# A depthwise convolution inside a mixer loop: four taps of 32 channels per product, and the preparation moved into the loop's own block

## The edit

The gated tokens are laid out anew: 8 groups of 32 channels, and on the partitions four copies of a group, each shifted by one more tap. One product takes four taps of 32 channels (128 rows of weights, 32 columns), so that a tile has 64 products; the four groups of a channel block write to the four quarters of the output's partitions, one after the other. The copies are made by 32 transfers from GpSimd's queue for the prompt and 32 for the samples, and GpSimd copies each tile's window of 158 tokens into a buffer before the products read it. The setup block is gone: its work stands in the loop's block, masks and gating on GpSimd, loads on the sync queue, the state's turning around the first tile. The first tile's convolution is done whole at its end, the samples' convolution within the first sample tile, and the stores of the shift states are issued by GpSimd. The diff, cut:

```diff
-        conv_made, conv_taken = [ctx.enter_context(nc.semaphore("rw_" + x)) for x in ("sample_conv_made", "sample_conv_taken")]
-
-        setup = nc.Block()
-        with ExitStack() as conv_ctx, setup:
-            conv = conv_inputs(nc, ident, t, cv, pb[0:2], conv_ctx)
-            setup.tensor(conv["tensor"])
-            setup.scalar(conv["scalar"])
-            setup.vector(conv["vector"])
...
-                pool.wait_ge(conv["parameters"], 16 * 5)
-                for b in range(CONV_B):
-                    for j in range(CONV_W):
-                        pool.tensor_scalar(cv["diag"][:, b, j, :], ident, cv["w"][:, b, j:j + 1], None, ALU.mult)
-
+        conv_made = ctx.enter_context(nc.semaphore("rw_sample_conv_made"))
+
+        conv = conv_inputs(nc, ident, t, cv, pb[0:2], ctx)
+        N_PAR, N_CONST = 14, 38
...
             load(0)
+            with nc.allow_non_contiguous_dma(reason="parameters by channel"):
+                loads = ((mu[:, :], t["mu_shift"].rearrange("(b p) -> p b", p=P)), (w0[:, :], t["w0"].partition_broadcast(P)),
+                         (chp[:, 0, :], t["a0"].rearrange("(b p) -> p b", p=P)), (chp[:, 1, :], t["k_k"].rearrange("(b p) -> p b", p=P)),
+                         (chp[:, 2, :], t["k_a"].rearrange("(b p) -> p b", p=P)), (lora[0:32, :], t["w_lora"]), (lora[32:64, :], t["a_lora"]),
+                         (lora[64:128, :], t["g_lora"]), (ln_g[:, :], t["lnx_g"].partition_broadcast(P)), (ln_b[:, :], t["lnx_b"].partition_broadcast(P)))
+                for dst, src in loads:
+                    sp.dma_start(dst, src).then_inc(par, 16)
+                sp.wait_ge(const, 1)
+                for h in range(H):
+                    sp.dma_start(rk_w[64 * (h % 2):64 * (h % 2) + 64, h // 2, h:h + 1], t["r_k"][h, :].unsqueeze(1)).then_inc(par, 16)
+            conv["sync"](sp)
             sp.wait_ge(*main["vec"].at("zs", 0))
             load(P)
+            conv["sync_weights"](sp)
...
+            assert n == N_CONST
+            conv["gpsimd"](pool)
+            with nc.allow_non_contiguous_dma(reason="states by channel"):
+                pool.dma_start(t["shift_p"].rearrange("o (b p) -> b p o", p=P), t["zT"][0:7, :, SEQ:SEQ + 1]).then_inc(shift_st, 16)
+                for b in range(7):
+                    pool.dma_start(t["shift_s"][:, b * P:(b + 1) * P].rearrange("j p -> p j"),
+                                   t["zT"][b, :, SEQ + 1:NT + 1].rearrange("p (j s) -> p j s", s=DEC_SEQ)[:, :, DEC_SEQ - 1]).then_inc(shift_st, 16)
+            pool.wait_ge(*main["pe"].at("conv", 0))
+            conv["window"](pool, P)
+            conv["gpsimd_store"](pool)
+            with pool.Fori(2, TILES) as i:
+                wait_loop(pool, passed, *main["pe"].at("conv", i - 1))
+                conv["window"](pool, i * P)
...
-                taps = iter(() if g["sample"] else [(b, j) for b in range(CONV_B) for j in range(CONV_W)])
+                taps = iter(() if g["sample"] and taps_of != "sample" else [(CONV_K * b + g, q) for b in range(CONV_B) for q in range(CONV_Q) for g in range(CONV_K)])
+
+                def convolve(n):
+
+                    mm = None
+                    for k, q in itertools.islice(taps, n):
+                        p0, b = CONV_C * (k % CONV_K), k // CONV_K
+                        if g["sample"]:
+                            mm = mul(bank(4)[p0:p0 + CONV_C, b * TS:(b + 1) * TS].rearrange("p (s t) -> p s t", t=DEC_SEQ), cv["diag"][:, k, q, :], cv["us"][:, k, :, CONV_K * q:CONV_K * q + DEC_SEQ], q == 0, q == CONV_Q - 1)
+                        else:
+                            mm = mul(bank(4)[p0:p0 + CONV_C, b * P:(b + 1) * P], cv["diag"][:, k, q, :], cv["window"][:, k, CONV_K * q:CONV_K * q + P], q == 0, q == CONV_Q - 1)
+                    return mm
 
                 def conv(n):
 
-                    mm = None
-                    for b, j in itertools.islice(taps, n):
-                        mm = mul(bank(4)[:, b * P:(b + 1) * P], cv["diag"][:, b, j, :], cv["up"][:, b, bass.ds(i * P + j, P)], j == 0, j == CONV_W - 1)
-                    return mm
+                    return None if taps_of == "late" else convolve(n)
...
+                    if taps_of != "late":
+                        pe.wait_ge(*conv_window.at("window", i))
                     pe.sem_inc(pe_passed, 1)
                 conv(2)
...
-                mm = conv(CONV_B * CONV_W)
-                if mm is not None:
+                if taps_of == "late":
+                    conv_ready(pe)
+                mm = convolve(CONV_G * CONV_Q)
+                if g["sample"]:
+                    if mm is not None:
+                        mm.then_inc(conv_made, 1)
+                else:
                     mm.then_inc(*s.step("conv"))
 
-            for b in range(CONV_B):
-                for j in range(CONV_W):
-                    mm = pe.matmul(bank(4)[:, b * TS:(b + 1) * TS].rearrange("p (s t) -> p s t", t=DEC_SEQ), cv["diag"][:, b, j, :], cv["us"][:, b, :, j:j + DEC_SEQ],
-                                   start=j == 0, stop=j == CONV_W - 1, skip_group_check=True)
-            mm.then_inc(conv_made, 1)
-            pe.wait_ge(conv_taken, 1)
+            conv_ready, conv_window = conv["ready"], conv["window_made"]
+            pe.wait_ge(par, 16 * N_PAR)
+            pe.wait_ge(const, N_CONST)
             keys_and_lora(main, 0)
             decays(main, 0)
-            body(main, 0, False, True)
+            conv["tensor_in"](pe)
+            body(main, 0, False, True, "late")
+            conv["tensor_out"](pe)
...
+            conv["sample_ready"](pe)
             keys_and_lora(samp, 0)
             decays(samp, 0)
-            body(samp, 0, False, True)
+            body(samp, 0, False, True, "sample")
...
-            act.wait_ge(conv_made, 1)
-            for b in range(CONV_B):
-                op = act.activation(cv["c"][:, b, SEQ:NT], bank(4)[:, b * TS:(b + 1) * TS], ACT.Identity, bias=cv["par"][:, 0, b:b + 1])
-            op.then_inc(conv_taken, 1)
-            act.activation(warm[:, :], eps[:, :], ACT.Sigmoid)
+            act.wait_ge(par, 16 * N_PAR)
+            act.wait_ge(const, N_CONST)
             front(main, 0)
-            body(main, 0, False, True)
+            conv["scalar_in"](act)
+            body(main, 0, False, True, True)
+            conv["scalar_out"](act)
...
+CONV_K = 4
+CONV_C = P // CONV_K
+CONV_G = CONV_B * CONV_K
+CONV_Q = (CONV_W + CONV_K - 1) // CONV_K
+
+
 def conv_buffers(nc, ctx):
 
 
     sb = lambda name, shape: ctx.enter_context(nc.sbuf_tensor("cv_" + name, shape, F32))
     pad = CONV_W - 1
-    return dict(up=sb("up", [P, CONV_B, pad + SEQ]), us=sb("us", [P, CONV_B, DEC_BATCH, pad + DEC_SEQ]), c=sb("c", [P, CONV_B, NT]),
-                w=sb("w", [P, CONV_B, CONV_W]), par=sb("par", [P, 3, CONV_B]), diag=sb("diag", [P, CONV_B, CONV_W, P]))
+    return dict(rows=sb("up", [P, CONV_G * (pad + SEQ)]), us=sb("us", [P, CONV_G, DEC_BATCH, pad + DEC_SEQ]), c=sb("c", [P, CONV_B, NT]),
+                w=sb("w", [P, CONV_G, CONV_Q]), par=sb("par", [P, 3, CONV_B]), diag=sb("diag", [P, CONV_G, CONV_Q, CONV_C]),
+                window=sb("window", [P, CONV_G, pad + P]))
...
+    def sync_weights(sp):
         with nc.allow_non_contiguous_dma(reason="parameters by channel"):
-            for b in range(CB):
-                sp.dma_start(w[:, b, :], t["conv_w"][:, b * P:(b + 1) * P].rearrange("w p -> p w")).then_inc(par_ld, 16)
+            sp.wait_ge(*pool_s.at("w", 0))
+            for k in range(CONV_K):
+                n = (CW + CONV_K - 1 - k) // CONV_K
+                for g in range(CONV_G):
+                    sp.dma_start(w[k * CONV_C:(k + 1) * CONV_C, g, 0:n], t["conv_w"][k:CW:CONV_K, g * CONV_C:(g + 1) * CONV_C].rearrange("w p -> p w")).then_inc(par_ld, 16)
...
+            pool.wait_ge(*act_s.at(f"sig{b}", 0))
+            pool.tensor_tensor(us[:, b, :, PAD:], z[:, b, SEQ:NT].rearrange("p (s t) -> p s t", t=DEC_SEQ), gate(b)[:, SEQ:NT].rearrange("p (s t) -> p s t", t=DEC_SEQ), ALU.mult)
+            pool.tensor_tensor(z[:, b, 0:SEQ], z[:, b, 0:SEQ], gate(b)[:, 0:SEQ], ALU.mult).then_inc(*pool_s.step(f"u{b}"))
+        for b in range(CB):
+            pool.wait_ge(*pool_s.at(f"u{b}", 0))
+        pool.memset(up[:, :, 0:PAD], 0.0)
+        pool.memset(up[:, :, PAD + SEQ - CONV_K + 1:PAD + SEQ], 0.0).then_inc(*pool_s.step("up"))
+        pool.wait_ge(*pool_s.at("up", 0))
+        for b in range(CB):
+            for g in range(CONV_K * b, CONV_K * b + CONV_K):
+                rows, _ = quarters(g)
+                for k in range(CONV_K):
+                    pool.dma_start(up[k * CONV_C:(k + 1) * CONV_C, g, PAD - k:PAD - k + SEQ], z[rows, b, 0:SEQ]).then_inc(up_st, 16)
+        pool.wait_ge(par_ld, 16 * PARS)
+        for g in range(CONV_G):
+            mm = pool.tensor_tensor(cv["diag"][:, g, :, :], two[:, :].unsqueeze(1).to_broadcast([P, CONV_Q, CONV_C]), w[:, g, :].unsqueeze(2).to_broadcast([P, CONV_Q, CONV_C]), ALU.mult)
```

(158 more changed lines are left out.)

59 lines of the change are left out of this document (removed).

## The computation

```python
def conformer_conv_mix(z_glu, conv0, W, i):
    u = z_glu[..., :C_CONV] * jax.nn.sigmoid(z_glu[..., C_CONV:])      # C_CONV = 256
    u_pad = jnp.concatenate([conv0, u], axis=1)
    c = causal_dwconv(u_pad, W['conv_w'][i], W['conv_b'][i])           # width 31, one filter per channel
    c = layernorm(c, W['conv_ln_g'][i], W['conv_ln_b'][i], CONV_LN_EPS)
    return jax.nn.silu(c), u_pad[:, -(CONV_W - 1):]

def _wkv7_step(S, inp):                                                # the recurrence of the other mixer
    rt, wt, kt, vt, at, bt = inp
    sa = jnp.einsum('bhvk,bhk->bhv', S, at)
    S = S * wt[:, :, None, :] + sa[..., None] * bt[:, :, None, :] + vt[..., None] * kt[:, :, None, :]
    return S, jnp.einsum('bhvk,bhk->bhv', S, rt)
```

## Baseline

| | before |
|---|---|
| median of 3 runs | 5214.45 us (5211.48 to 5216.57) |
| the profiled execution's own time | 5207.9 us |
| span of the profiled execution | 5206.1 us |
| TensorE busy over the span | 4239.2 us (81%) |
| VectorE, ScalarE, GpSimd busy over the span | 2523.2, 1947.1, 378.8 us |
| convolution products of the loop (1984 instructions) | first start at 822.3 us, last at 1490.7 us |
| weight load and product of one such instruction | 192 ns and 275 ns, overlapping its neighbours |

### Its profile

The page is one execution under the profiler, slowest core; times in us unless marked ns, Lnnn a source line. Parts: engine busy times, 40 slices in busy tenths (PEclk is TensorE's granted clock), DMA queues, the critical chain, the costliest instruction groups (busy, mean ns, idle before and its releaser), DMA issues. The chain is left out here.

```text
span 5206.1 us, 69803 instructions
## 1 busy us (share of the span) xinstructions
PE 4239.2 (81%) x26052; PEld 3569.9 (69%) x26052; DVE 2523.2 (48%) x5187; ACT 1947.1 (37%) x3342; POOL 378.8 (7%) x579
## 2 busy tenths in 40 slices
PE   7768849999977378656754478799999998999999
PEld 7667838888866145433431247699999998878787
DVE  4889825777755456788615623332222222122233
ACT  3667732333332367577644333221111111011143
POOL 1111140000000011000020000000000000000000
PEclk9889968999988579777887689899999999999999
DMA  5342340000000311000032116522121123534221
GB/s 189 104 137 67 95 71 13 17 14 14 10 9 6 88 44 37 13 3 4 5 116 86 66 67 206 160 55 50 49 50 47 36 50 101 173 131 141 91 74 58
DMA packets 339287, 357.09 MB, mean 69 GB/s; under 512 B 146651, under 2 KB 288777, under 8 KB 332681
## 3 DMA queue, kind: packets, MB, share of 16 engines
q1 hardware_dynamic: 292665, 180.43, 12.8%
q0 software_dynamic: 46416, 173.92, 9.9%
HBM read 233.22 MB, written 122.19 MB: 68 GB/s over the span
## 5 line engine op out<-in xcount | busy, mean ns | idle before, releaser
L1097 PE MATMUL fu_ps<-fu_h_hi,fu_w_lo 128*128 128x424 f32 (+1 forms) x1760 | 624.6, 355 | 34.2 <-DVE fu_h_lo L1155 31.4
L1098 PE MATMUL fu_ps<-fu_h_lo,fu_w_hi 128*128 128x424 f32 (+1 forms) x1760 | 623.6, 354 | 0.0
L1099 PE MATMUL fu_ps<-fu_h_hi,fu_w_hi 128*128 128x424 f32 (+1 forms) x1760 | 623.6, 354 | 0.0
L1338 PE MATMUL fd_ps<-fd_w_lo,fd_a_hi 128*128 128x512 f32 (+1 forms) x1088 | 427.8, 393 | 23.1 <-DVE fd_w_lo L1469 19.0
L1339 PE MATMUL fd_ps<-fd_w_hi,fd_a_lo 128*128 128x512 f32 (+1 forms) x1088 | 425.8, 391 | 0.0
L1340 PE MATMUL fd_ps<-fd_w_hi,fd_a_hi 128*128 128x512 f32 (+1 forms) x1088 | 425.6, 391 | 0.0
L1097 PEld LDWEIGHTS fu_ps<-fu_h_hi,fu_w_lo 128*128 128x128 f32 x1760 | 332.6, 189 | 41.4 <-issue 35.8
L1098 PEld LDWEIGHTS fu_ps<-fu_h_lo,fu_w_hi 128*128 128x128 f32 x1760 | 332.7, 189 | 5.7
L1099 PEld LDWEIGHTS fu_ps<-fu_h_hi,fu_w_hi 128*128 128x128 f32 x1760 | 332.6, 189 | 5.7
L1128 ACT ACTIVATE fu_gpre<-fu_ps 128x424 f32<-128x424 f32 (+1 forms) x110 | 56.2, 514 | 680.2 <-PE fu_ps L1099 680.2
L3018 PE MATMUL ap_ps<-ident,ap_lg 128*128 128x128 f32 x1088 | 195.8, 329 | 114.4 <-ACT ap_lg L3097 73.7
(11 more groups left out here) (595 smaller groups left out, 9125.2 us busy)
## 6 DMA issues: line engine op xcount, KB each, us to landing
fd_x<-x SPq DMA_DIRECT2D x48, 512.0 KB, 4.7
aT<-fu_gate POOLq DMA_DIRECT2D x22, 1056.0 KB, 7.8
fu_w_raw<-in_ffn_up SPq DMA_DIRECT2D x44, 512.0 KB, 5.4
fd_a<-aT SPq DMA_DIRECT2D x32, 704.0 KB, 4.8
x<-fd_x POOLq DMA_DIRECT2D x32, 512.0 KB, 3.0
fd_w_raw<-in_ffn_down SPq DMA_DIRECT2D x10, 1024.0 KB, 12.1
zT<-pi_zc POOLq DMA_DIRECT2D x44, 212.0 KB, 2.2
za<-pi_za POOLq DMA_DIRECT2D x16, 546.0 KB, 3.1
```

The costliest lines, as they stand in the source:

```text
L1097: pe.matmul(out, wl, hh, start=(k == 0), stop=False)
L1098: pe.matmul(out, wh, hl, start=False, stop=False)
L1099: mm = pe.matmul(out, wh, hh, start=False, stop=(k == KD - 1))
L1338: pe.matmul(out, a_hi[:, s, k, 0:n], w_lo[:, k, cols], start=first, stop=False)
```

## Timing with the edit

The edit saved 1.2% of the run time.

The changed kernel takes 5150.4 us (median of 4 runs, 5148.9 to 5153.0) against 5213.1 us: ratio 0.9879, 95% interval 0.9862 to 0.9896, 62.7 us less. The profiled execution took 5151.1 us, its span is 5149.5 us (before 5206.1).

The account below looks back on a forecast made before the run. The prediction took TensorE to bound the mixer loop, busy 402 of 420 us. From 5213.1 us it took 55 us in the loop and 0 to 10 us at the start, giving 5155 us, range 5110 to 5205.

Parts of the forecast that it names:

- Two terms: Mixer loop: 3.7 us per tile over 15 tiles, 55 us; start: a gain of 0 to 10 us.
- The step on what the start gives back: Start: first tile can begin some 60 us earlier, waits return nearly all, leaving a gain of 0 to 10 us.
- The step on the loop: Mixer loop, tile's end: 2.2 to about 6 us won per tile, 3.7 taken, 55 us over 15 tiles.
- its lower bound: Tile's end: VectorE's wait for the next tile's first product falls, so at least 2.2 us per tile are won.
- The overlap of the column quarters: Products on column quarters overlap: 0.03 to 0.05 us each, 4 to 6 us per tile, 8 to 10 less on TensorE.
- The rival named in the forecast: Quarters don't overlap, tile stays 41.9 us, GpSimd's queue holds second tile's window 25 us longer: 5240 us; slower 0.09.

## Review

### Why the prediction was right, and why for half the wrong reasons

The time forecast was 5155 us and the kernel took 5150.4 us. But the forecast took 55 us from the loop and at most 10 from the start, and the trace shows 21 us from the loop and 35 from the start. Two terms were mis-sized in opposite directions, and that their errors cancelled is luck.

**Main cause: the first tile runs beside the preparation.** Before, the loop began only after the setup block and the samples' convolution. After, the first tile's products of rw_X and rw_XT start 70.8 us earlier, counted from the start of the mixer's work, and at the end of the second tile 35.0 us are left. Of the 70.8 us, some 55.8 are VectorE's earlier begin of the first tile (12.5 us after the start instead of 68.3), and 18.5 a shorter wait for TensorE, from which the samples' convolution of 26.7 us was moved to the first sample tile; 4.4 are lost again ahead of these products, where VectorE's shift takes 5.55 us instead of 1.16 beside GpSimd's gating. With the first tile held until the preparation was in place, the kernel took 5202.9 us, so that 9.8 of the 62.7 us of gain were left, and its second tile ended 7.7 us later than in the kernel before the change, although the samples' convolution stayed moved. That hold also waited for the rows of the samples, up to 19 us that the first tile doesn't need, so the price of the missing overlap lies between some 33 and 52 us (an estimate, 52.5 less 19). Cheaper diagonals (4.6 instead of 39.9 us) and quicker stores (6.1 instead of 22.7 us of issue) did not make the preparation shorter: in the changed kernel the first window waited 21.7 us, after all else was done, for the 32 transfers of the shifted rows.

**The step on what the start gives back failed.** The forecast had the first tile some 60 us earlier and expected nearly all of that to be returned by waits for the rows and for GpSimd's queue. The waits were named rightly and are in the trace, 11.3 us for the first window and 14.8 for the second, and VectorE lost 3.2 us more beside GpSimd's gating behind the first products (one instruction of 3.84 us, 0.69 otherwise). That is 29.3 of the 35.8 us returned; the rest is spread, 2.2 us of it on turning the states between the two tiles. What was returned is half of the 70.8 and not nearly all. GpSimd issued its 32 sample transfers in 17.95 us and the seven shift stores in 6.10. With the second window copied ahead of them the kernel took 5140.4 us, 10 us less than the changed kernel.

**The step on the loop failed at its lower bound.** The overlap of the column quarters came as forecast: 60 instructions in 1.94 us, 0.032 us each, where 0.03 to 0.05 was estimated. With the same products in an order that keeps them on one quarter they took 0.092 us each, so it is the order that counts and not the narrower weights (whether adding to one place of PSUM in a row has a part in it was not tested apart). The kernel in that order took 5165.2 us, so that 48 of the 62.7 us of gain were left without the overlap. The Trainium skill, in "TensorE: Matmul & The Clock Gate", section "Measured speedup vs the span model", lists 2.38 times for three column tiles with 512 columns of data; here four quarters with 128 gave 2.8 times (0.092 over 0.032). But the forecast said that at least 2.2 us, and likely 3.7, would be won per tile, and a tile fell by 1.26 us only. From the decay products to the products of rw_X and rw_XT a tile did win 2.8 us (11.62 us before, 8.79 after); what was missed are two costs that the faster stretch itself brings on:

- GpSimd's copy of the next window now starts when the stretch ends, beside VectorE's rw_Kc, which takes 1.46 us instead of 0.42 and delays VectorE's whole list. With that copy on ScalarE rw_Kc took 0.42 us again and the wait behind it 1.32 us instead of 2.36. The Trainium skill, in "SBUF — State Buffer", section "Who interferes with whom", says that a VectorE instruction with two inputs in SBUF contends with a GpSimd instruction that reads SBUF; the trace agrees, 1.04 us here. Beside a GpSimd product of 4.51 us VectorE's two instructions for rw_XT, each with one input from PSUM, took 0.74 us, as elsewhere.
- TensorE, at the full clock (0.99) in 3.79 us at the tile's start of which it waits 2.36, comes back at a granted clock of 0.53, near the 1.2 GHz level; the rw_X and rw_XT products take 3.55 us with the clock low, and from their start to the next products of rw_X it is 1.6 us longer than before (4.42 us against 2.83). With eight products that nobody reads added in that wait the same products took 1.16 us at most in every tile instead of 2.08, and the kernel took 5134.0 us, 16 us less with more work; in five of 13 tiles the decay products lost the clock instead. The length of the wait alone does not decide: with the second window copied ahead of GpSimd's sample transfers, the wait of 2.36 us was the same and one tile came through it at the full clock.

With ScalarE copying the windows the first cost is gone and at this place the second too: a tile took 38.55 us on average in the profiled run, 3.63 less than before the change, and 37.8 to 38.4 where the clock held. That is near the 3.7 us of the forecast, which had chosen it between 2.2 and 6 without working it out: the chain was read rightly, the closeness of the number is in part luck, and the collision that the change sets off was left out.

**The rival named in the forecast** (quarters don't overlap, and GpSimd holds the second tile beyond its old time) did not come about: they overlap, and the second tile ended 35 us earlier than before.

**What stays open:** 2.5 us behind the mixer, what decides in which tile and at which place TensorE loses its clock, and why the kernels with ScalarE's copy and with the held start scatter by more than the changed kernel does.

### What to carry to other kernels

When a phase of preparation stands in a block of its own, look first at what could run beside it: here the start brought 35 us and the loop 21, though 14 us of products per tile became three times as fast. When work on the bounding engine gets shorter, ask what was hidden behind it: which copy is released earlier and beside whom it then runs, and whether the engine comes back from its new waits at a lower clock. Check a forecast that comes out right term by term against the trace; two errors of some 30 us each stood in this one and cancelled.

### What the runs showed of the hardware

- Products on the four column quarters in turn: 0.032 us per instruction (128 rows, 32 columns of weights, 128 columns of data), 0.092 us when they stay on one quarter, 0.114 us for the full width before.
- GpSimd's two-input product of 128x2048 took 4.89 us, and the pair of VectorE instructions beside it 5.55 instead of 1.16 us; its copy of 128x1264 (1.25 us) made one VectorE product of 0.42 us last 1.46. A pair of VectorE instructions with one input from PSUM each took 0.74 us beside such a product and 0.76 us beside such a copy, as without them.
- In the changed kernel TensorE came back at the lower clock from a wait of 2.36 us in all 13 tiles from the third to the 15th (the next eight instructions took 2.07 or 2.08 us). With GpSimd's copy moved to ScalarE it kept the clock behind waits of 0.91 to 1.32 us at the same place (1.15 or 1.16). With useless products in the wait, which cut it to 0.38 us, they took 1.06 to 1.16. With GpSimd's second window copied ahead of its sample transfers the wait was 2.36 us again, and in one tile the clock stayed at 1.00.
